# Hybrid decoder layer on 8 cores: transposing loads, casting loads and gate stores put in another order

**Trace summary.** The page is one execution under the profiler, slowest core; times in us unless marked ns, Lnnn a source line. Parts: engine busy times, 40 slices in busy tenths (PEclk is TensorE's granted clock), DMA queues, the critical chain, the costliest instruction groups (busy, mean ns, idle before and its releaser), DMA issues.

```text
span 3017.4 us, 48736 instructions; the slowest of 8 cores (2987.5 to 3017.4 us)
## 1 busy us (share of the span) xinstructions
PE 2806.0 (93%) x14637; PEld 1297.2 (43%) x14912; DVE 1612.8 (53%) x2256; ACT 1104.8 (37%) x1995; POOL 1446.9 (48%) x1394
## 2 busy tenths in 40 slices
PE   6999999999999997994889999997799999999999
PEld 3444444444445543541344444443344444444444
DVE  5847747748623462452245555554474473572671
ACT  3423424424311251122565555553142141240340
POOL 4735726537516752851154444445384263361550
PEclk9999999999999998997999999999899999999999
DMA  9767476385386799489645555448687655446432
GB/s 186 123 145 181 72 175 147 57 213 127 63 202 135 161 239 140 85 148 180 175 87 152 147 147 149 138 131 160 180 132 106 153 86 124 102 74 140 100 55 84
DMA packets 345498, 407.53 MB, mean 135 GB/s; under 512 B 237984, under 2 KB 240032, under 8 KB 345248
## 3 DMA queue, kind: packets, MB, share of 16 engines
q1 hardware_dynamic: 298656, 254.39, 32.8%
q0 software_dynamic: 46592, 150.00, 29.3%
HBM read 380.25 MB, written 117.44 MB: 165 GB/s over the span
## 4 chain that ended last, share of the span: by engine, by line
PE 82%; DMA 5%; SPq 4%; issue 3%; ACT 3%; DVE 3%; POOL 1%; ACTq 0%; DVEq 0%; POOLq 0%
PE ps L413 58%; PE ps L535 20%; SPq L1538 2%; PE ps L579 1%; DMA hB<-xn 1%; DMA sig_s<-tfB 1%; PE ps L660 1%; DMA x<-xM 1%; PE ps L602 1%; PE ps L666 1%; SPq L1543 1%; ACT xnM L902 0%; PE ps L630 0%; SPq L1533 0%; DMA zsh<-z_s 0%
## 5 line engine op out<-in xcount | busy, mean ns | idle before, releaser
L535 PE MATMUL ps<-wdn,hid 128*128 128x512 bf16 x2761 | 607.8, 379 | 6.6 <-DMA wdn<-w1d 2.0
L413 PE MATMUL ps<-tt,ws 128*128 128x512 bf16 x2035 | 504.8, 380 | 15.2 <-ACT tmp L781 12.8
L1262 POOL TENSOR_TENSOR hid<-tmp,tmp 128x512 bf16<-128x512 f32 x173 | 218.8, 1265 | 523.9 <-PE ps L413 262.4
L535 PEld LDWEIGHTS ps<-wdn,hid 128*128 128x128 bf16 x2816 | 275.6, 98 | 336.2 <-issue 4.6
L413 PE MATMUL ps<-h,wup 128*128 128x512 bf16 x1451 | 349.9, 383 | 6.9 <-DVE h L919 3.5
L413 PEld LDWEIGHTS ps<-tt,ws 128*128 128x128 bf16 x2076 | 201.6, 98 | 264.0 <-issue 26.0
L1395 POOL TENSOR_TENSOR pt<-et,EB 128x512 bf16<-128x512 bf16 (+1 forms) x128 | 157.0, 1247 | 241.9 <-ACT et L884 241.8
L413 PE MATMUL ps<-hB,wS 128*128 128x512 bf16 x1001 | 228.9, 387 | 47.1 <-ACT tfB L843 44.1
L413 PE MATMUL ps<-hB,wG 128*128 128x512 bf16 x995 | 226.2, 382 | 20.4 <-DMA hB<-xn 18.8
L1223 POOL TENSOR_TENSOR ws<-wup 128x512 bf16<-128x512 bf16 x173 | 232.6, 1344 | 0.0
L1221 POOL TENSOR_TENSOR ws<-wup 128x512 bf16<-128x512 bf16 x173 | 207.3, 1198 | 37.0 <-DMA wup<-w2u 33.8
(11 more groups left out here) (128 smaller groups left out, 3854.7 us busy)
## 6 DMA issues: line engine op xcount, KB each, us to landing
wup<-w1u POOLq DMA_DIRECT2D x88, 512.0 KB, 6.1
wup<-w2u POOLq DMA_DIRECT2D x88, 512.0 KB, 6.4
sg<-sig_s SPq DMA_DIRECT2D x128, 256.0 KB, 3.4
xr<-x SPq DMA_DIRECT2D x46, 512.0 KB, 5.0
xl<-x SPq DMA_DIRECT2D x46, 512.0 KB, 5.8
sig_s<-tfB POOLq DMA_DIRECT2D x64, 256.0 KB, 6.1
sig_s<-tfB SPq DMA_DIRECT2D x64, 256.0 KB, 5.8
xM<-x SPq DMA_DIRECT2D x32, 512.0 KB, 4.2
```

The costliest lines, as they stand in the source:

```text
L413: inst = e.matmul(out, lhs(k), rhs(k), start=first and k == 0, stop=k == n - 1, skip_group_check=not first)
L535: inst = e.matmul(ps[:, b, :], hid[f][:, T * i + 128 * q:T * i + 128 * q + 128], wdn[f][:, 512 * hf:512 * hf + 512], start=f == 0, stop=f ...
L1262: e.tensor_tensor(out=hid[f][:, T:2 * T], in0=tmp[3 + u % 3][:], in1=tmp[6 + u % 2][:], op=ALU.mult).then_inc(*tick("pool", "hid", tag, p, ...
```

**Starting point.**

| | before |
|---|---|
| time, median of 3 runs | 3033.04 us (3025.02 to 3420.52) |
| time of the profiled execution | 3018.93 us |
| its span, slowest core | 3017.4 us (cores: 2987.5 to 3017.4) |
| TensorE (PE) busy | 2806.0 us, 93% |
| VectorE (DVE) busy | 1612.8 us, 53% |
| GpSimd (POOL) busy | 1446.9 us, 48% |
| ScalarE (ACT) busy | 1104.8 us, 37% |
| chain that ended last | PE 82%, DMA 5%, SyncE's queue (SPq) 4%, issue 3% |
| SPq L1538 (the transposing loads of hM) in the chain | 2% |
| queue q0, casting and other GpSimd loads and stores | 150.00 MB, 29.3% of 16 engines |
| queue q1, SyncE's | 254.39 MB, 32.8% of 16 engines |

**Reference program.**

```python
x = x + 0.5 * swiglu(rmsnorm(x), w_in1, w_out1)         # hidden width 2816
h = rmsnorm(x)
[conv_glu | q | k | v | g_conv | g_attn] = h @ w_in      # widths 2048, 1024, 256, 256, 1024, 1024
z = a * sigmoid(g)                                      # a, g = halves of conv_glu
z = causal depthwise conv of z (width 31) + bias
a = silu(layernorm(z)) @ w_proj
b = sliding_window_gqa(q, k, v) @ w_o                   # window 128, 16 query and 4 key heads of 64, QK norm, bias, sinks
x = x + (sigmoid(g_conv) * a + sigmoid(g_attn) * b) @ w_out
x = x + 0.5 * swiglu(rmsnorm(x), w_in2, w_out2)
```

**Patch.** The hB tile 4 is loaded with tiles 0 to 3 at the end of the first FFN instead of at position 52.1. The turned inputs of the attention come earlier or elsewhere: hM's tile 0 at 66.2 (was 106.4) and its tile 1 at 120.2, with waits for the last wS load and two rows of the convolution; tile 2 waits for two wM loads, and the further wM loads wait for it. The wS loads of three steps move to 74.4, 78.4 and 82.4, the wQ loads start one position earlier and are closer. All 128 gate stores are on SyncE's queue; 64 were on GpSimd's. The first wM loads wait for cact's tile 0. Cact's tile 7 is loaded at the first scores of the last attention tile, and the first weights of the second FFN wait for it; later weights of that FFN wait for its transposing loads of h.

```diff
--- before.py
+++ after.py
@@ -119,10 +119,11 @@
             ev.append((at_[("glu", *gl[n - 1][1:], 3)] + 1.3, "wG", gl[n + 3][1], gl[n + 3][2]))
     for n, (p, s, c) in enumerate(gt):
         if n + 2 < 16 and n > 0:
-            ev.append((at_[("gate", *gt[n - 1][1:], 3)] + 1.3, "wS", gt[n + 2][1], gt[n + 2][2]))
-    ev += [(12.6, "EB", 0), (20.6, "EB", 1), (26.5, "lnconst"), (30.5, "lnbconst"), (52.1, "hB", 4), (58.2, "hB", 5), (60.2, "hB", 6),
-           (62.2, "hB", 7), (62.8, "EBexp"), (106.4, "hM0")]
-    ev += [(98.6 + 3 * j, "wQ", j) for j in range(6)]
+            p = at_[("gate", *gt[n - 1][1:], 3)] + 1.3 if not 5 < n < 9 else 74.4 + 4 * (n - 6)
+            ev.append((p, "wS", gt[n + 2][1], gt[n + 2][2]))
+    ev += [(12.6, "EB", 0), (20.6, "EB", 1), (26.5, "lnconst"), (30.5, "lnbconst"), (58.2, "hB", 5), (60.2, "hB", 6),
+           (62.2, "hB", 7), (62.8, "EBexp"), (66.2, "hM", 0), (120.2, "hM", 1)]
+    ev += [(97.6 + 2.2 * j, "wQ", j) for j in range(6)]
     for s in range(2):
         for r in range(16):
             ev.append((25.6 + 0.7 * r if s == 0 else 90.6 + 0.6 * r, "stat", s, r))
@@ -133,8 +134,6 @@
             ev.append((first + gap * k, "ln", s, r))
             ev += [(first + gap * (k + 1) + 0.02, "n1", s, r), (first + gap * (k + 1) + 0.3, "n2", s, r),
                    (first + gap * (k + 1) + 1.4, "si", s, r)]
-        if s == 1:
-            ev.append((first + gap * 4.6, "hM1"))
     return sorted(ev, key=lambda v: v[0])
 
 
@@ -1265,6 +1264,8 @@
         def down(tag, p):
             if p < 3:
                 e.wait_ge(*(at("mm", tag, p, "M4", FC - 1) if WIN else at("mm", tag, p, "b", FC - 1, 1)))
+                if tag == "c":
+                    e.wait_ge(*at("h", "c", p + 1, 1))
                 for f in range(6):
                     load_up(tag, p + 1, f)
             elif tag == "a":
@@ -1324,7 +1325,6 @@
         e.wait_ge(*at("mm", "a", 3, "dn", 15))
         for b_ in zsh:
             e.memset(b_[:, :, 0:2], 0.0).then_inc(*tick("pool", "zero", b_.name))
-        _, tf = conv_banks()
         e.dma_start(out=kk[0][:], in_=kk_d[0]).then_inc(*tick("kk0", "kk", 0, by=16))
         for _, what, *a in conv_steps():
             if what == "toep":
@@ -1348,12 +1348,6 @@
                 if m > 1:
                     e.wait_ge(*at("toep", 4 * (m - 2) + 3))
                 e.dma_start(out=kk[m % 2][:], in_=kk_d[m % 8]).then_inc(*tick("kk%d" % (m % 2), "kk", m, by=16))
-            elif what == "gate" and a[0] == 0:
-                s, c, i = a
-                for j in range(2):
-                    k = tf["gate", s, c, i, j]
-                    e.wait_ge(*at("tanh", s, c, i, j))
-                    e.dma_start(out=sig_d[4 * s + i, 2 * c + j], in_=tfB[k][:]).then_inc(*tick("sgp%d" % k, "sig", s, c, i, j, by=16))
             elif what == "wG":
                 load_pair("G", *a)
             elif what == "wS":
@@ -1372,6 +1366,7 @@
                     *tick("pool", "var", s, r))
                 e.wait_ge(*at("var", s, r))
                 e.tensor_tensor(out=brs[:, c], in0=brs[:, c], in1=mh[:, 0:1], op=ALU.pow).then_inc(*tick("pool", "brs", s, r))
+        e.wait_ge(*at("cactT", 0))
         load_wm(0)
         load_wm(1)
         for what, *a in att_steps():
@@ -1394,14 +1389,15 @@
                         e.wait_ge(*at("et", t, n, p, 0, i))
                         e.tensor_tensor(out=p_[:, i, c], in0=e_[:, i, c], in1=EB[p][:, i, c], op=ALU.mult).then_inc(*tick("pool", "pt", t, n, p, i))
                     if u < 10:
+                        if u == 0:
+                            e.wait_ge(*at("hM", 2))
                         if u < 6:
                             load_wm(2 + u)
                         else:
                             load_wo(u - 6)
                     if t == NT - 1 and 2 <= 2 * n + p < 6:
                         if (n, p) == (1, 0):
-                            e.wait_ge(*at("mm", "qk", 7, 7))
-                            e.wait_ge(*at("mm", "v", 7, 3))
+                            e.wait_ge(*at("cactT", 7))
                         load_up("c", 0, 2 * n + p - 2)
                 else:
                     mp = slice(None) if blk else slice(0, 64)
@@ -1418,6 +1414,7 @@
                 e.wait_ge(*at("mrg", t, fc, 1))
                 e.tensor_tensor(out=mg[:, fc, :], in0=sg[2 * m % 6][:], in1=sg[(2 * m + 1) % 6][:], op=ALU.add).then_inc(*tick("pool", "mg", t, fc))
         e.wait_ge(*at("mg", 7, 7))
+        e.wait_ge(*at("h", "c", 0, 1))
         load_up("c", 0, 4)
         load_up("c", 0, 5)
         if WIN and not DSUMS:
@@ -1487,7 +1484,7 @@
                 e.wait_ge(*(at("mm", tag, p, "M4", FC - 1) if WIN else at("mm", tag, p, "b", FC - 1, 1)))
                 e.wait_ge(*at("hid", "a", 3, 21, 0))
                 e.wait_ge(*at("hid", "a", 3, 21, 1))
-                for t in range(4):
+                for t in range(5):
                     hb_load(t)
                 row(cbias, cb_d, "cbias")
             for k in range(1, 18):
@@ -1533,6 +1530,13 @@
             e.dma_start_transpose(out=hB[t % 5][:], in_=xn2_d[T * t:T * t + T, :]).then_inc(*tick("hB%d" % (t % 5), "hB", t, by=16))
 
         def hm_load(t):
+            if t == 1:
+                e.wait_ge(*at("wS", 1, 7))
+                e.wait_ge(*at("si", 1, 14))
+                e.wait_ge(*at("si", 1, 15))
+            elif t == 2:
+                e.wait_ge(*at("wM", 0))
+                e.wait_ge(*at("wM", 1))
             for tb in range(4):
                 e.wait_ge(*at("xn2", 4 * t + tb))
             e.dma_start_transpose(out=hM[t == 1][:], in_=xn2_d[T * t:T * t + T, :]).then_inc(*tick("hM%d" % (t == 1), "hM", t, by=16))
@@ -1582,7 +1586,7 @@
                     e.dma_start(out=zsh[c % 4][:, :, 2:130], in_=zr[:, :, 0:128]).then_inc(*tick("zi%d" % (c % 4), "zsh", s, c, by=16))
                 else:
                     e.dma_start(out=zsh[c % 4][:], in_=zr[:, :, 126:256]).then_inc(*tick("zi%d" % (c % 4), "zsh", s, c, by=16))
-            elif what == "gate" and a[0] == 1:
+            elif what == "gate":
                 s, c, i = a
                 for j in range(2):
                     k = tf["gate", s, c, i, j]
@@ -1606,10 +1610,8 @@
                 for m in (29, 30, 31):
                     e.wait_ge(*at("stored", "a", m))
                 e.dma_start(out=EB[j][:], in_=eb_d[:, j * 1536:(j + 1) * 1536].rearrange("p (a n) -> p a n", n=T)).then_inc(*tick("eb%d" % j, "EB", j, by=16))
-            elif what == "hM0":
-                hm_load(0)
-            elif what == "hM1":
-                hm_load(1)
+            elif what == "hM":
+                hm_load(a[0])
         for j in range(2):
             e.wait_ge(*at("mm", "gate", 1, 7, 3, 1))
             gate_load(j)
@@ -1635,14 +1637,13 @@
                     if m > 2:
                         e.wait_ge(*at("mg", (m - 3) // 8, (m - 3) % 8))
                     gate_load(m)
-                if fc == 7 and t + 1 < NT:
-                    if t + 1 < NT - 1:
-                        e.wait_ge(*at("mm", "merge", t, 7, 0))
-                        cact_load(t + 1)
-                    else:
-                        e.wait_ge(*at("mm", "qk", 7, 7))
-                        e.wait_ge(*at("mm", "v", 7, 3))
-                        cact_load(t + 1)
+                if fc == 7 and t + 1 < NT - 1:
+                    e.wait_ge(*at("mm", "merge", t, 7, 0))
+                    cact_load(t + 1)
+            elif what == "scores" and a == [NT - 1, 0, 0, 0]:
+                e.wait_ge(*at("mm", "qk", 7, 7))
+                e.wait_ge(*at("mm", "v", 7, 3))
+                cact_load(7)
             elif what == "outp" and a[2] == 1:
                 t, tb, _ = a
                 m = 4 * t + tb
```

**After the run.** The kernel now needs 3.3% less time.

The changed kernel takes 0.967 of the time before, 95% interval 0.957 to 0.977. The other two took 2933.7 and 2938.5 us, and the profiled one has a span of 2932.1 us where the kernel before had 3017.4, which is 0.972. The kernel before was executed again beside the experiments, with a median of 3020.7 us over 17 executions; against it 2936 us is 0.972 too.

What follows compares the result with a forecast made beforehand. TensorE, busy for 93% of the span, sets the time. Expected back: 46 + 17 + 13 = 76 us, less 2 + 4 = 6 us charged, so 70 us off 3033: about 2960 us, range 2905 to 3025.

Steps and rivals of the forecast that it cites:

- The second half's stall: Convolution stage, 1350 to 1430 us: gate stores behind one 49.67 us transposing load starve TensorE; 49 us lost, about 46 back.
- The first half's stall: Convolution stage, 1090 to 1165 us: TensorE idle for 20.2 us, 17 us expected back.
- What slows the loads in the first half: Casting loads in flight slow transposing loads; hB5 to hB7 and hM's first tile move where none is, 17 us back.
- The end: 2040 to 2135 us: 24.3 us idle, about 18 too much; last cact tile before second FFN's weights, 13 us back.
- The fifth load ahead of the last down projection: SyncE's queue, ahead of that projection's stores: one more transposing load, share 11 us, mostly hidden, 2 us charged.
- The weight loads that wait: At the start of the attention and of the second FFN, weight loads wait for transposes: 4 us charged.
- The way to the slower side: 64 gate stores on SyncE's queue behind otherwise slow transposes: 49 plus some 20 us, about 3095; over 2% slower: 0.07.

**Why the prediction was right.**

It forecast 2960 us, 2.4% under the 3033 before, by transposing loads that no longer run beside casting loads. Measured were 0.967 (0.957 to 0.977) and about 2936 us. The direction held, and so did the mechanism in the second half of the convolution stage; in the first half casting loads were only a part of it. The time came out 24 us below the forecast. About 14 us of this lie in the starting value, since the kernel before took 3018.9 us in its profiled execution and 3020.7 us later (median) where the forecast started from 3033. The stages gained 84 us where 70 were forecast, 14 more, and 3 us were rounded away (3033 - 70 is 2963).

The main cause. The gain is mostly the 80 us by which the convolution stage shortened (567.5 to 487.0 us, median of the cores), and this comes from transposing loads that are not in flight together with GpSimd's transfers any more. The overlap itself is shown for one load. With hM's tile 0 put back amid the casting weight loads and nothing else changed, its load held SyncE's queue for 19 to 52 us instead of 5 to 7, and the stage took 31 us longer on the four cores compared. With the load in that same late place, but the casts kept away by waits, it took 7 to 9 us, and the stage was within about 5 us of the changed kernel's. With loads in the casts' place that go by the same queue into the same buffers and don't cast, it took 7 to 10 us, with the same stage within 5 us. These loads also read half the bytes from HBM, so whether the cast or the bytes make the difference is open. For the rest the order alone was put back: all of the first half costs 25 us, all of the second 42, and for the last 13 of the 80 us no run shows the cause.

The way to TensorE is the queue's order: in the kernel before, in 80 us around the longest load, ScalarE waited 63.2 us for gate stores that stood behind it, and TensorE stood idle for 44 us; after the change, in 1300 to 1378 us, ScalarE waits 16.0 us and TensorE not at all.

The Trainium skill, page DMA: Bandwidth & Descriptors, section Rules for kernel authors, says that a transpose next to ordinary DMAs needs nothing. As a rule on correct data nothing here speaks against it; in time these runs differ from it, by up to 52 us beside casting loads for a load that otherwise takes 6. The Trainium skill, same page, section SWDGE vs HWDGE vs iDMA, says that transfers issued by GpSimd and those issued by SyncE feed different internal queues of each DMA engine, which takes turns between them. No run here shows these turns. What the traces show is that in the overlap the engines were nine tenths busy while mostly 30 to 60 GB/s moved; what makes them slow is open.

Point by point:

- The second half's stall (49 us lost in 1350 to 1430, 46 of them expected back). The mechanism is right, and the size is near: the second half put back as it was costs the stage 42 us. Behind the last matmul that reads wG the stage got 55 us shorter (172.6 to 118.0 us, medians); 13 of these were not lost again with either half put back alone, and what brings them is open.
- The first half's stall (20.2 us idle in 1090 to 1165, 17 expected back). This term was too small: up to the last matmul that reads wG the stage got 26 us shorter (395.8 to 369.4 us), and the first half put back as it was costs 25. The prediction read idle time in one window of one core and left out the lower clock there (0.90) and the idle time before and after it. Medians over eight cores: 22 us idle in 1085 to 1180 before, about 1 or less after.
- What slows the loads in the first half. The prediction named casting loads alone and counted the move of the gate stores to SyncE's queue only as a risk. This step was wrong in part. The loads of hB's tiles 5 to 7 took 17 us together after the change, 24 with the three casting loads put back, 33 with the gate stores put back on GpSimd's queue, which don't cast, and 44 with both; the stage took 0, 5 and 11 us longer. Loading hB's tile 4 at its old place as well made it 25.
- The sum of the two, 63 us, stood against 80 measured. Both terms were too small, each by about 9 us: 17 against 26, and 46 against 55. These are the terms that were mis-sized.
- The end (13 us). Too large for most cores: the median core gained 6, core 6, from whose trace the forecast was read, 16. With the end put back, four cores lost 10 to 15 us and the other four 3.4 or less. The forecast took the bad luck of the slowest core for the rule.
- The fifth load ahead of the last down projection (2 us charged). The five hold SyncE's queue for 50.7 us where the four held it for 43.9 (each on the slowest core of its kernel), and the next stage starts no later (885.2 and 886.0 us): it cost nothing.
- The weight loads that wait (4 us charged). At the start of the attention the chain now runs through cact's tile, the first wM loads and hM 2, one behind another, and the attention stage is 3 us longer (571.7 to 574.5). In the second FFN it cost nothing (847.6 and 847.9).
- The way to the slower side, that the gate stores on SyncE's queue would stand behind loads that are slow for another reason. It did not come: with 128 gate stores on that queue, hB 5 to 7 and hM 0 took 3.9 to 7.3 us on every core. (Its own terms, 49 and 20 us on top of 3033, give 3102 us and not the 3095 that it names.)

The chain at the start of the attention, core 3 after the change (start, us, what):

```profile
1384.13 10.11 DMA cact<-cact_s
1395.55 8.36 DMA wM<-wm
1404.18 6.98 DMA hM<-xn
```

These three, 25.5 us in a row, are the order that keeps the loads apart: cact first, then the casts, then hM 2. The kernel before had issued its first wM loads earlier, and TensorE idled nearly as long there (24.3 of 92 us on its slowest core, now 25.3), so most of that idle time is older than the change.

**What to carry to other kernels.**

When a load that should take 5 us holds its queue for 30 to 50, look at what the other DMA queues carry in that stretch, not at its size: a DMA share of nine tenths at 104 GB/s, where the same stretch moves 250 to 280 otherwise, is the sign. Put transposing loads where no casting load is in flight, by place if the order allows and by waits on landing if not; both work here. Judge the cost by what stands behind the load in its queue, by how many buffers hide it (two sources of delay cost 5 and 0 us alone and 11 together), and on all cores, since an overlap can cost one core 20 us and its neighbour nothing: with three casting loads put back, one core of eight lost 20 us and the median none.

**What was not expected of the hardware.**

- The slowdown is mutual: 512 KB weight loads that land in about 10 us after the change landed in 41 to 51 us beside a transposing load that took 50 us.
- It depends on what else is in flight: beside the row of casting loads in the second half the same load took 19 to 52 us, beside loads of bf16 rows issued in their place on the same queue 7 to 10 us. In the first half, one load beside the casting loads put back took 9 to 17 us, two beside float32 stores on GpSimd's queue 9 to 18 us, and beside SyncE's own float32 stores all took 4 to 7 us.
- It differs from core to core with one program: 19.3 to 51.7 us for the same load in one execution.
